# Hybrid decoder step on eight cores: mixers scheduled two blocks ahead, output projection inside the feed-forward, casts spaced out, row stores begun by GpSimd

**Profile.** One profiled execution on the slowest core, in us unless ns is written; L12 is line 12 of the kernel. 1 busy time (PEld: TensorE's weight loads), 2 busy tenths in 40 slices (PEclk: granted clock), 3 DMA queues, 4 the chain that ended last, 5 costly groups with the idle time before them and its releaser, 6 DMA issues.

```text
span 1902.3 us, 28200 instructions; the slowest of 8 cores (1875.3 to 1902.3 us)
## 1 busy us (share of the span) xinstructions
PE 1645.2 (86%) x9238; PEld 813.7 (43%) x9238; DVE 853.2 (45%) x1796; ACT 710.2 (37%) x1314; POOL 146.4 (8%) x172
## 2 busy tenths in 40 slices
PE   4670899969889889996899989998989999999996
PEld 2330344435444445543454445444544444544442
DVE  3540252453543723446444653445263373535524
ACT  2231433343324534334432444244422453334432
POOL 1100110010100100101001110001010010000001
PEclk9885899989999989999899999999989999999998
DMA  9999998475565885568876784327333264321542
GB/s 201 150 196 185 149 184 191 146 216 124 145 153 114 182 194 166 137 144 183 210 189 168 171 250 155 129 103 219 111 104 118 75 210 158 116 89 68 188 155 89
DMA packets 103564, 296.51 MB, mean 156 GB/s; under 512 B 16960, under 2 KB 67040, under 8 KB 79328
## 3 DMA queue, kind: packets, MB, share of 16 engines
q1 hardware_dynamic: 49056, 238.72, 37.6%
q0 software_dynamic: 53664, 55.64, 24.0%
q10 hardware_dynamic: 704, 0.35, 0.1%
HBM read 325.46 MB, written 68.62 MB: 207 GB/s over the span
## 4 chain that ended last, share of the span: by engine, by line
PE 62%; DMA 14%; DVE 9%; issue 7%; ACT 4%; another core or an unknown queue 2%; DVEq 0%; SPq 0%; ACTq 0%; POOL 0%; POOLq 0%
PE pst L750 40%; PE pst L1000 19%; DMA wc<-s_fr 4%; DMA s_row<-x 3%; DVE s_acc L1247 2%; DMA s_row<-xp 2%; DMA s_mr<-wc 2%; DMA s_acc<-xp 1%; DMA wc<-s_mr 1%; ACT s_junk L1022 1%; DVE s_acc L1250 1%; DMA s_fr<-wc 1%; ACT s_sring L1207 1%; PE pst L790 1%
## 5 line engine op out<-in xcount | busy, mean ns | idle before, releaser
L750 PE MATMUL pst<-s_xbF,s_fr 128*128 128x512 bf16 (+1 forms) x2560 | 518.6, 355 | 9.9 <-ACT s_sring L1207 7.3
L1000 PE MATMUL pst<-s_fr,s_hbuf 128*128 128x512 bf16 x2176 | 503.6, 382 | 5.5 <-ACT s_hbuf L1210 2.7
L750 PEld LDWEIGHTS pst<-s_xbF,s_fr 128*128 128x128 bf16 x2560 | 234.1, 100 | 261.0 <-issue 35.9
L1207 ACT ACTIVATE s_sring<-pst 128x512 f32<-128x512 f32 x320 | 168.6, 530 | 397.5 <-PE pst L750 337.2
L1000 PEld LDWEIGHTS pst<-s_fr,s_hbuf 128*128 128x128 bf16 x2176 | 210.1, 98 | 245.8 <-issue 19.4
L750 PE MATMUL pst<-s_xbM,s_mr 128*128 128x512 bf16 (+3 forms) x1280 | 255.6, 348 | 56.8 <-DMA s_mr<-wc 46.2
L1542 DVE SCALAR_TENSOR_TENSOR s_acc<-s_acc,pst 128x512 f32<-128x512 f32 x204 | 139.0, 687 | 211.1 <-PE pst L1000 210.7
L750 PEld LDWEIGHTS pst<-s_xbM,s_mr 128*128 128x128 bf16 (+1 forms) x1280 | 113.7, 98 | 182.4 <-issue 67.9
L1535 DVE TENSOR_TENSOR s_hbuf<-s_sring 128x512 bf16<-128x512 f32 x120 | 73.4, 612 | 249.4 <-ACT s_sring L1207 249.4
L750 PE MATMUL pst<-s_mr,s_ymix 128*128 128x512 bf16 x544 | 126.9, 387 | 15.7 <-ACT s_ymix L1176 14.7
L1210 ACT ACTIVATE s_hbuf<-s_sring 128x512 bf16<-128x512 f32 x200 | 113.1, 566 | 19.0 <-ACT s_sring L1207 0.8
(11 more groups left out here) (163 smaller groups left out, 1266.5 us busy)
## 6 DMA issues: line engine op xcount, KB each, us to landing
s_fr<-wc SPq DMA_DIRECT2D x128, 1024.0 KB, 6.1
s_mr<-wc SPq DMA_DIRECT2D x44, 1024.0 KB, 6.5
wc<-w_ff POOLq DMA_DIRECT2D x32, 1024.0 KB, 36.3
x<-s_acc SPq DMA_DIRECT2D x17, 512.0 KB, 10.6
s_acc<-x SPq DMA_DIRECT2D x17, 512.0 KB, 9.5
s_acc<-xp SPq DMA_DIRECT2D x16, 512.0 KB, 18.4
yp<-s_acc SPq DMA_DIRECT2D x16, 512.0 KB, 3.6
s_mr<-wc SPq DMA_DIRECT2D x7, 1056.0 KB, 6.7
```

What stands on the lines that cost most here:

```text
L750: ins = pe.e.matmul(out, lhsT, rhs, start=start and i == 0, stop=stop and i == len(pieces) - 1, **kw)
L1000: ins = pe.e.matmul(b.c(0, 512), hidden(k, q, hc, c * 128, 128), w.c(hc * 512, 512), start=hc == 0, stop=hc == 7)
L1207: act.e.activation(r.c(0, tn), bank("up", k, q, hc, t).c(0, tn), AF.Relu).then_inc(*free("up", k, q, hc, t))
```

**Starting point.**

| | before |
|---|---|
| median of 3 runs | 1906.63 us (1902.17 to 1910.98) |
| the profiled execution | 1903.87 us |
| its span on the slowest core | 1902.3 us (cores 1875.3 to 1902.3) |
| TensorE busy | 1645.2 us, 86% |
| VectorE busy | 853.2 us, 45% |
| ScalarE busy | 710.2 us, 37% |
| GpSimd busy | 146.4 us, 8% |
| mean granted TensorE clock, slowest core | 0.951 |

**Reference program.**

```python
def decoder_layer(x, hist_a, s0, hist_c, p):
    ...
    mix, new_a, new_s, new_c, v_rows = token_mixers(
        x, hist_a, s0, hist_c, w_in, a_conv_w, b_gate_w2, b_gate_b, b_norm_g,
        c_conv_w, c_conv_b, c_ln_g, c_ln_b, d_ln_g, d_ln_b, d_ws, d_bs, w_out)
    x = layer_norm(ALPHA * x + mix, ln1_g, ln1_b)
    h = jnp.square(jax.nn.relu(x @ w_ff1)) @ w_ff2
    x = layer_norm(ALPHA * x + h, ln2_g, ln2_b)
    return x, new_a, new_s, new_c, v_rows

# token_mixers: z = x @ w_in, then
#   A short gated convolution, B gated linear attention, C gated depthwise convolution of 31 taps,
#   D chunked spatial gating; y = concatenate([y_a, y_b, y_c, y_d]) @ w_out
# D_MODEL 1024, D_FF 4096, DEPTH 2, x_prompt (8, 2048, 1024), x_sample (128, 8, 1024)
```

**Patch.**

- The list of stages: the transposes of mixer 1 go amid the convolutions of mixer 0; from then on the mixer of block k+2 is woven into the feed-forward of block k, and the output projection of block k+1 stands in the middle of that mixer, ahead of its `ah` stage. The last `up` stages of a block stand alone, and the output projection goes through all chunks for one half of the columns, then for the other. The ring of mixer tiles follows the new order.
- The start: the small loads and most of the accumulator rows are issued in another order; the casts of layer 0 (`wy`) are spaced by 11 us instead of 8 us of the list's own count of TensorE time.
- The casts of layer 1 (`wx`, eight in each of blocks 1 to 3, the last has seven) are issued at the places of CASTS_AT. Before they stood beside all `dn` stages of chunk 1, the last two in the last quarter of the block.
- A weight load (`wl`) is issued at the earliest 16 us of the list's count ahead of the tile's first use, and before it came right behind the last use of the buffer's former tile.
- `st` moves from SyncE to GpSimd.

```diff
--- before.py
+++ after.py
@@ -68,9 +68,10 @@
 
 
 FRING = [("m", 0, ti) for ti in MORDER[2:]] + [("f", k, j) for k in range(NBLK) for j in ff_tiles(k)]
-MRING = [("m", 0, 0), ("m", 0, 1), ("f", 0, 0), ("f", 0, 1)]
-for _k in range(1, NBLK):
-    MRING += [("m", _k, ti) for ti in MORDER] + [("f", _k, 0), ("f", _k, 1)]
+MRING = [("m", 0, 0), ("m", 0, 1), ("f", 0, 0), ("f", 0, 1)] + [("m", 1, ti) for ti in MORDER]
+for _k in range(2, NBLK + 1):
+    _m = [("m", _k, ti) for ti in MORDER] if _k < NBLK else []
+    MRING += _m[:1] + [("f", _k - 1, 0), ("f", _k - 1, 1)] + _m[1:]
 PLACE = {t: ("fr", i) for i, t in enumerate(FRING)}
 PLACE.update({t: ("mr", i) for i, t in enumerate(MRING)})
 DEPTH_OF = {"fr": 3, "mr": 2}
@@ -171,7 +172,7 @@
         for c in range(n):
             out += ([("pause", k)] if c == 0 else []) + [("turn", k, c)] + ([("xr", k, c + 2)] if c + 2 < n else [])
     if k % NSB == 0:
-        out += [("mcon", k), ("dw", k)]
+        out += [("mcon", k), ("dw", k)] if k else []
     out += [("lr", k), ("v", k, 0), ("gate", k), ("v", k, 1)]
     if s:
         out += [("v", k, 2)]
@@ -204,7 +205,7 @@
 
 
 def op_stages(k):
-    return [("op", k, c, ch) for c in range(nchunks(k)) for ch in range(2)]
+    return [("op", k, c, ch) for ch in range(2) for c in range(nchunks(k))]
 
 
 def up_stages(k, q):
@@ -265,24 +266,31 @@
     return u[0] + u[1] + u[2] + d[0] + u[3] + u[4] + d[1] + u[5] + u[6] + d[2], u[7], d[3]
 
 
-def tail_stages(k):
-
-    _, ups, dn = ff_parts(k)
-    if k + 1 == NBLK:
-        return ups + dn
-    n = nchunks(k + 1)
-    return spread(ups, op_stages(k + 1), 1, 0.5) + spread(dn, [("tr", k + 1, c) for c in range(n)], len(dn) - n - 1, 1)
-
-
 def all_stages():
-    first = op_stages(0) + [("tr", 0, c) for c in range(nchunks(0))]
-    turns = [x for x in mixer_stages(1) if x[0] in ("pause", "x0", "turn")]
-    rest = [x for x in mixer_stages(1) if x not in turns]
-    fs = ff_parts(0)[0]
-    out = mixer_stages(0) + spread(first[:8], turns, 1, 0.4) + weave(first[8:] + fs[:20], rest) + fs[20:] + tail_stages(0)
-    for k in range(1, NBLK):
-        fs = ff_parts(k)[0]
-        out += (weave(fs, mixer_stages(k + 1)) if k + 1 < NBLK else fs) + tail_stages(k)
+
+
+    fs, ups, dn = ff_parts(0)
+    m0, m1 = mixer_stages(0), mixer_stages(1)
+    turns = [x for x in m1 if x[0] in ("x0", "turn")]
+    i = m0.index(("cconv", 0, 0, 0))
+    out = m0[:i] + spread(m0[i:], turns, 1, 0.4) + op_stages(0)
+    m1 = [x for x in m1 if x not in turns]
+    out += spread(m1[:9], [("tr", 0, c) for c in range(nchunks(0))], 6, 1) + weave(fs[:20], m1[9:])
+    for k in range(NBLK):
+        if k:
+            fs, ups, dn = ff_parts(k)
+        else:
+            fs = fs[20:]
+        ms = []
+        if k + 2 < NBLK:
+            ms = mixer_stages(k + 2)
+            i = ms.index(("ah", k + 2, 0))
+            ms = ms[:i] + op_stages(k + 1) + ms[i:]
+        elif k + 1 < NBLK:
+            ms = [("pause", k), ("pause", k)] + op_stages(k + 1)
+        out += weave(fs, ms) + ups
+        n = nchunks(k + 1) if k + 1 < NBLK else 0
+        out += spread(dn, [("tr", k + 1, c) for c in range(n)], len(dn) - n - 1, 1)
     return out
 
 
@@ -293,12 +301,19 @@
     def later(us, *stage):
         todo.append((now + us, len(out) + len(todo), stage))
 
-    later(0.0, "ln", 0, 0)
-    later(0.0, "ln", 0, 1)
-    for c in range(min(NACC, len(CHUNKS))):
-        later(0.0 if c < 4 else 20.0, "al", *CHUNKS[c])
+    for c in range(4):
+        later(0.0, "al", 0, c)
+    later(0.0, "mcon", 0)
+    later(0.0, "dw", 0)
+    for i, t in enumerate([("m", 0, 0), ("m", 0, 1)] + FRING[:3]):
+        later(0.0, "ws", 0, t)
+        for c in range(4, NACC):
+            if i == 2:
+                later(0.0, "al", *CHUNKS[c])
+    later(40.0, "ln", 0, 0)
+    later(90.0, "ln", 0, 1)
     for i, j in enumerate([0, 1] + ff_tiles(0)):
-        later(8.0 * i, "wy", 0, j)
+        later(8.0 * i if i < 2 else 16.0 + 11.0 * (i - 2), "wy", 0, j)
     for s in stages:
         while todo and min(todo)[0] <= now:
             x = min(todo)
@@ -306,7 +321,7 @@
             out.append(x[2])
         due = []
         if s[0] == "tr":
-            due = [("n0", s[1], 0, s[2]), ("n1", s[1], s[2]), ("n1b", s[1], s[2]), ("nc", s[1], s[2])]
+            due = [(a, s[1]) + z + (c,) for c in range(s[2] + 2) for a, z in (("n0", (0,)), ("n1", ()), ("n1b", ()), ("nc", ()))]
         elif s[0] in ("x0", "op") and acc_seq(s[1], s[2]) >= NACC:
             k, c = CHUNKS[acc_seq(s[1], s[2]) - NACC]
             due = [("n0", k, 1, c), ("n2", k, c), ("n2b", k, c)]
@@ -321,7 +336,7 @@
             later(0.9, "n0", k, 0, s[2])
             later(2.0, "n1", k, s[2])
             later(4.5, "n1b", k, s[2])
-            if s[2] < 2:
+            if s[2] < 2 and not k:
                 later(4.6, "nc", k, s[2])
         elif s[0] == "dn" and s[2] == 3 and s[3]:
             c = s[4]
@@ -334,12 +349,15 @@
                 later(11.0, "al", *CHUNKS[a])
             if c == nchunks(k) - 1 and k == NSB - 1:
                 later(9.0, "ln", k + 1, 1)
+        if s == ("up", k, 3, 7) and k + 1 < NBLK:
+            later(0.0, "nc", k + 1, 0)
+            later(0.1, "nc", k + 1, 1)
         if s[0] == "tr" and s[2] + 2 < nchunks(k):
             later(0.0, "nc", k, s[2] + 2)
-        if s[0] == "tr" and s[2] >= nchunks(k) - 2 and 1 <= k < NBLK - 1:
-            later(0.0, "xr", k + 1, s[2] - nchunks(k) + 2)
-        if s[0] == "tr" and s[2] == nchunks(k) - 1 and k == NSB - 1:
-            later(1.0, "ln", k + 1, 0)
+        if s[0] == "tr" and s[2] >= nchunks(k) - 2 and k + 2 < NBLK:
+            later(0.0, "xr", k + 2, s[2] - nchunks(k) + 2)
+        if s == ("op", NSB - 1, nchunks(NSB - 1) - 1, 1):
+            later(12.0, "ln", NSB, 0)
     while todo:
         x = min(todo)
         todo.remove(x)
@@ -353,22 +371,31 @@
     for t in PLACE:
         first.setdefault(first_stage(t), []).append(t)
         last.setdefault(last_stage(t), []).append(t)
-    out = [("wl", t[1], t) for t in [("m", 0, 0), ("m", 0, 1)] + FRING[:3]]
+    use, now = {}, 0.0
     for s in stages:
         for t in first.get(s, ()):
-            if t[0] == "m" and t[1] == 0:
-                out.append(("ws", 0, t))
+            use[t] = now
+        now += us_of(s)
+    out, todo, now = [("wl", t[1], t) for t in [("m", 0, 0), ("m", 0, 1)] + FRING[:3]], [], 0.0
+    for s in stages:
+        while todo and min(todo)[0] <= now:
+            todo.sort()
+            t = todo.pop(0)[1]
+            out.append(("wl", t[1], t))
         out.append(s)
+        now += us_of(s)
         for t in last.get(s, ()):
             if tile_after(t):
-                out.append(("wl", tile_after(t)[1], tile_after(t)))
-        if s[0] == "dn" and 0 < s[1] < NSB and s[4] == 1:
-            i = (s[1] - 1) * 8 + s[2] * 2 + s[3]
+                todo.append((max(now, use[tile_after(t)] - 16.0), tile_after(t)))
+        if s[0] == "dn" and 0 < s[1] < NSB and s[2:] in CASTS_AT:
+            i = (s[1] - 1) * 8 + CASTS_AT.index(s[2:])
             if i < 23:
                 out.append(("wx", s[1], i))
     return out
 
 
+
+CASTS_AT = [(0, 0, 3), (0, 1, 1), (0, 1, 3), (1, 0, 1), (1, 0, 3), (1, 1, 1), (1, 1, 3), (2, 0, 1)]
 CHUNKS = [(k, c) for k in range(NBLK) for c in range(nchunks(k))]
 STAGES = with_transfers(with_followers(all_stages()))
 
@@ -1573,7 +1600,7 @@
                     i, = a
                     tile = ("m", 4, i) if i < 5 else ("f", 4, i - 5)
                     n = wcols(tile)
-                    pool.wait_ge(*got("dn", k, i % 8 // 2, i % 2, 1))
+                    pool.wait_ge(*got("dn", k, *CASTS_AT[i % 8]))
                     pool.e.dma_start(out=DAP(wc_d, (23 + i) * 128 * WCOLS, [[WCOLS, 128], [n, 8], [1, n]]), in_=wsrc(1, tile)).then_inc(*up16("wx%d" % i, 1))
                 elif stage == "dw":
                     l = layer(k)
@@ -1596,6 +1623,15 @@
                     f = stat(k, w, c)
                     pool.wait_ge(*at("nv", k, w, c))
                     pool.e.tensor_tensor(f.c(14, 1), f.c(13, 1), cNH.c(0, 1), ALU.pow).then_inc(*up("nr", k, w, c))
+                elif stage == "st":
+                    c, = a
+                    name = "%d" % (acc_seq(k, c) % NACC)
+                    pool.wait_ge(*at("nx", k, 1, c))
+                    if layer(k):
+                        dst = ys_d.ap() if c == 4 else DAP(yp_d, gid(k, c) * 128 * 1024, [[1024, 128], [1, 1024]])
+                    else:
+                        dst = DAP(x2_d, gid(k, c) * 128 * 1024, [[1024, 128], [1, 1024]])
+                    pool.e.dma_start(out=dst, in_=acc(k, c).c(0, 1024)).then_inc(*up16("acs" + name, k, c))
 
 
         def sync(sp):
@@ -1692,15 +1728,6 @@
                 elif stage == "dn2" and has_sample(k):
                     sp.wait_ge(*at("vt", k))
                     sp.e.dma_start(out=DAP(nvs_d, l * 128 * 256, [[256, 128], [1, 256]]), in_=s.vt.c(0, 256)).then_inc(*up16("nvs", k))
```

(9 more changed lines are left out.)

**Estimate beforehand.** The prediction took TensorE, busy 1645 of 1902 us, as the bound, with only idle time and the clock to win. Its terms, 28 + 45 + 7 + 20 - 23 = 77 us, gave 1830 us, 1780 to 1888 in 8 of 10 cases.

**Outcome.** The edit cost 0.65% of the run time.

| | before | after |
|---|---|---|
| median, measured side by side | 1908.81 us (6 runs) | 1919.75 us (6 runs) |
| ratio to before, 95% interval | | 1.0065 [1.0038, 1.0092] |
| span of the profiled core | 1902.3 us | 1920.1 us |
| TensorE busy | 1645.2 us | 1644.7 us |
| mean granted TensorE clock, that core | 0.951 | 0.942 |

The medians leave out nothing, the ratio leaves out runs that were disturbed as a whole. The change makes the kernel slower by 0.65%, some 12 us, where 1830 us was forecast.

What follows compares the result with a forecast made beforehand.

Steps and rivals of the forecast that it cites:

- Start: At the kernel's start, TensorE's 44.5 us wait for a w_out tile, late behind casts on full DMA engines: 28 us won.
- TensorE's waits for mixer rows: At the block boundaries, 63 us of waits for rows queued on GpSimd behind late casts: 45 us won.
- The part about layer 1: At block boundaries, row loads stand in GpSimd's queue behind casts issued late in the block; part of the 45 us term.
- Row waits, 18 us left: At the block boundaries, what the forecast left of 63 us of mixer-row waits after taking 45 us as won.
- Stores on GpSimd: On GpSimd, stores delay its small powers: about 3 us lost.
- Output projection out of the tail: At the tail of the block, LayerNorm and transposes no longer wait on the output projection: 5 to 10 us won.
- Sample mixer of block 2 squeezed: Beside block 0's shortened feed-forward, its small-step chain must fit and its tiles load while DMA is full: 20 us lost.
- Clock, 20 us back: Around the long wait and row waits, TensorE's lowered clock recovers at four places: some 20 us won.
- the strongest way to the other side: First 350 us: DMA stays full, mixer loads queue behind casts, rows behind stores; near 1925 us; all slower outcomes 0.09.

**Why the prediction was wrong.**

The forecast was a gain of 77 us, to 1830 us; the kernel went from 1908.81 to 1919.75 us, slower by 0.65% [0.38, 0.92].

**The main cause.** The change starts the row loads of mixer 2 during block 0's feed-forward, when GpSimd's DMA queue is full of weight casts of layer 0. The third and fourth of them were issued at 259 and 261 us and landed only after 61.5 us, and TensorE waited 58.8 us at one blow. With nothing changed but the last six casts issued behind these row loads, the loads landed in 10.4 us, the wait was 7.7 us and the kernel took 1872.25 us instead of 1919.75: this order alone costs 47.5 us, and without it the change would have been a gain of 1.8% [1.65, 1.96].

**The second cause.** Stores that GpSimd issues in order hold the row loads behind them until the LayerNorm of the stored rows is done, and they stand ahead of those loads in its DMA queue; how much each of the two costs is not shown. With the stores back on SyncE the kernel took 1907.24 us (12.5 us less), and with the casts moved as well 1853.74 us against 1872.25 (18.5 us less). In the kernel before, the stores moved to GpSimd made it slower by 0.97% [0.8, 1.13], with 23.5 us more of row waits. With the casts moved and the stores left on SyncE, the rest of the change is a gain of 2.7% [2.5, 2.9]; that is the forecast's direction, and about 52 of its 77 us.

Point by point:

- *Start, 28 us won of the 44.5 us wait for a w_out tile, which the full DMA engines make late.* The size is right, and even more, but the reason was not: TensorE's waits for tiles of that ring went from 46.2 us in total to 7.3, yet the tile was not one of w_out. It was the first tile of mixer 1, and 26.9 of the 44.5 us passed before SyncE issued its load at 168.20 us, as its list had it wait first for its writes of block 0's mixer tiles to the bf16 image (19.6 to 30.6 us each), one by one. The load then took 17.5 us. The change also puts these writes at the start (25 to 78 us); the load went out at 137.08 us and took 14.0. That the size came out so near is in part luck; neither the early writes nor the spaced casts were tried alone. In the first 250 us TensorE was busy for 178.6 us, against 141.2 before. The lead of 37 us was gone within the next 100 us, where it was busy for 39.2 us against 97.4.
- *TensorE's waits for mixer rows, 63 us, of which 45 won, since the last cast of a block comes well before its end and no casts stand where rows are fetched.* This is the step that failed. The argument looked at the casts of layer 1 at the old fetch places and took for granted that no casts stand where rows are fetched. The change also makes a new fetch place, in the middle of block 0, and the casts of layer 0 are still being issued there. Row waits rose to 118.4 us, 58.8 of them at this place. The part about layer 1 held: in the kernel with the casts of layer 0 moved and the stores on SyncE, putting only the casts of layer 1 back at their old places raised the waits for prompt rows from 47.1 to 82.6 us, and in the kernel before a row load issued 2.1 us behind such a cast took 29.2 us to land.
- *Row waits, 18 us left.* With the casts moved and the stores on SyncE 50.6 us remain of the 63 (47.1 for prompt rows, 3.5 for the sample rows). The row loads still follow small LayerNorm powers in GpSimd's list; one of them, issued right behind such a power at 927.98 us, took 9.1 us to land, all of it on the critical chain. How much each of the two costs stays open.
- *Stores on GpSimd, 3 us, by delaying its small powers.* The wrong victim and the wrong size. VectorE waited for the powers of the LayerNorms for 1.1 us in total and for those of the mixers for 2.5 us, while the stores' place cost 12.5 to 18.5 us, with the row loads behind them late.
- *Output projection out of the tail, 5 to 10 us.* In line with the trace: the transposes that waited 11.7 us in total for normed rows before do not wait for them after. Not tried alone.
- *Sample mixer of block 2 squeezed, 20 us lost.* Too large, by the traces; not tried alone. TensorE's waits for VectorE results of the small steps (6.0, 4.4, 3.1 and 2.8 us are the largest between 350 and 500 us, 16.3 in all) add up to little more than those of the same mixer in its old place (3.1, 3.0, 2.3, 2.2 and 1.9 us, 12.5 in all), and no wait for its tiles shows between 250 and 600 us. What it did cost there is the wait for its rows.
- *Clock, 20 us back.* It went the other way. In the two stretches of 50 us over which the new wait lies (250 to 350 us) the granted clock was 0.65 and 0.71, a mix of its two levels, 2.4 and 1.2 GHz, and the mean fell from 0.951 to 0.942. Part of the price of a wait is paid after it: eight transposes of rows took 0.45 us ahead of the wait and 1.03 us right behind it. In the kernel with the casts moved and the stores on SyncE the mean was 0.956. TensorE was busy there for 1647.8 us of 1851.8, against 1645.2 of 1902.3 before, so what came back was idle time and hardly any clock.

The forecast did name this mechanism, two mixers' rows queued behind the casts and behind stores on GpSimd, as the strongest way to the other side, with 1925 us, but gave all slower outcomes 9 in 100. The trace of the kernel before could have raised that: casts in the first 200 us took a median of 90.9 us to land in it, with the DMA share at 1.03 until about 300 us, and the new fetch place lies inside that time.

By the Trainium skill, page "DMA: Bandwidth & Descriptors", section "Queues, rings and completion order", each DMA engine takes turns between the queues that it has work for, a whole packet from one queue's ring at a time. The traces agree: SyncE's 1 MB loads landed in 13.1 to 21.8 us while GpSimd's queue had a backlog of casts, and the row loads behind the casts took 61.5 us. The same page, section "SWDGE vs HWDGE vs iDMA", says that a DMA that casts can only be issued from GpSimd. No run here shows that; by it, the f32 rows that are loaded as bf16 could not simply be given to SyncE, and the order within GpSimd's queue is what is left to set.

**What to carry to other kernels.**

When a change moves a load to an earlier time, list what its queue holds at the new time, not only what it holds at the old one: a queue that carries long casts ahead of what is needed soon turns slack into a wait as long as its backlog. Time to landing of small transfers, set beside that of large ones from another queue in the same stretch, tells a backlog (256 KB in 61.5 us against 1 MB in 13.1 to 21.8 us here) from engines that are merely full. An issuing engine that also waits for results, as GpSimd does here for the LayerNorms, hands each such wait on to every load behind it in its list, so an idle engine (9% busy) is not a free place for stores.

**What the runs showed of the hardware that was not expected.**

- With the DMA share at 1.02 to 1.05, loads of 1 MB from SyncE's queue still landed in 13.1 to 21.8 us, and a load of 256 KB from GpSimd's queue took 61.5 us. With fewer casts ahead of it the latter took 10.4 us; the share was 0.95 to 1.03 for the first six of them and 0.20 after that.
- GpSimd issued five casts of 1 MB within 10.1 us (215.62 to 225.69 us) and was then idle for 33 us, and the row load that it issued next landed only at 321 us, 95 us after the last of the casts had been issued. Nothing on the engine itself showed that its queue had so much work.
